# HGRN2 drain: two low weight halves move to GpSimd, and the order of TensorE and VectorE around them changes

**Profiler page.** One profiled execution on the slowest core, in us unless ns is written; L12 is line 12 of the kernel. 1 busy time (PEld: TensorE's weight loads), 2 busy tenths in 40 slices (PEclk: granted clock), 3 DMA queues, 4 the chain that ended last, 5 costly groups with the idle time before them and its releaser, 6 DMA issues.

```text
span 1414.2 us, 21998 instructions
## 1 busy us (share of the span) xinstructions
PE 1401.3 (99%) x8095; PEld 1193.8 (84%) x8095; DVE 989.0 (70%) x1730; ACT 664.3 (47%) x1115; POOL 101.1 (7%) x128
## 2 busy tenths in 40 slices
PE   9999999999999999999999999999999999999999
PEld 8888888798887878888878877899888988888878
DVE  7787788764667676766666677667656678777892
ACT  6343434353555565656565666554333433443440
POOL 2122211100000000000000000000000012122110
PEclk9999999999999999999999999999999999999999
DMA  6322223143222222222222221413334132322211
GB/s 187 90 69 76 64 60 87 57 124 114 75 75 76 75 75 75 74 74 74 74 75 75 75 74 31 132 51 104 90 90 118 51 86 62 89 69 74 81 46 60
DMA packets 211685, 113.42 MB, mean 80 GB/s; under 512 B 3743, under 2 KB 209889, under 8 KB 211602
## 3 DMA queue, kind: packets, MB, share of 16 engines
q1 hardware_dynamic: 211202, 112.02, 27.6%
q0 software_dynamic: 400, 0.28, 0.1%
HBM read 110.18 MB, written 2.10 MB: 79 GB/s over the span
## 4 chain that ended last, share of the span: by engine, by line
PE 93%; DVE 4%; ACT 2%; issue 1%; DMA 0%; POOL 0%; POOLq 0%; SPq 0%; DVEq 0%; ACTq 0%
PE ps L617 35%; PE ps L602 35%; PE scores L776 4%; PE scores L617 4%; PE scores L977 2%; PE ps L1008 2%; PE ps L991 2%; PE ps L957 2%; PE ps L805 1%; PE ps L631 1%; DVE w_lo L1679 1%; PE ps L807 1%; PE scores L794 1%; PE ps L816 0%; PE ps L1020 0%
## 5 line engine op out<-in xcount | busy, mean ns | idle before, releaser
L617 PE MATMUL ps<-w_hi,op_hi 128*128 128x512 f32 (+1 forms) x880 | 320.3, 364 | 2.5 <-DVE op_lo L1737 1.4
L602 PE MATMUL ps<-op_hi,w_hi 128*128 128x512 f32 (+1 forms) x800 | 319.5, 399 | 0.0
L617 PE MATMUL ps<-w_lo,op_hi 128*128 128x512 f32 (+1 forms) x880 | 309.4, 352 | 0.0
L617 PE MATMUL ps<-w_hi,op_lo 128*128 128x512 f32 (+1 forms) x880 | 308.8, 351 | 0.0
L602 PE MATMUL ps<-op_lo,w_hi 128*128 128x512 f32 (+1 forms) x800 | 305.7, 382 | 0.0
L602 PE MATMUL ps<-op_hi,w_lo 128*128 128x512 f32 (+1 forms) x800 | 304.6, 381 | 0.0
L1679 DVE TENSOR_TENSOR w_lo<-raw,w_hi 128x1024 fp32r<-128x1024 f32 x200 | 238.9, 1219 | 20.7 <-ACT w_hi L1198 20.6
L1198 ACT ACTIVATE w_hi<-raw 128x1024 fp32r<-128x1024 f32 x200 | 202.7, 1051 | 37.6 <-PE ps L617 13.0
L617 PEld LDWEIGHTS ps<-w_hi,op_hi 128*128 128x128 f32 x880 | 166.6, 189 | 26.7 <-issue 5.5
L617 PEld LDWEIGHTS ps<-w_lo,op_hi 128*128 128x128 f32 x880 | 166.4, 189 | 23.1
L577 POOL TENSOR_TENSOR scratch<-scratch 128x256 f32<-128x256 f32 x112 | 94.6, 844 | 1267.5 <-DVE scratch L1854 951.3
(11 more groups left out here) (217 smaller groups left out, 1853.2 us busy)
## 6 DMA issues: line engine op xcount, KB each, us to landing
raw<-in_b_w_in SPq DMA_DIRECT2D x80, 512.0 KB, 3.9
raw<-in_a_w_in SPq DMA_DIRECT2D x64, 512.0 KB, 4.2
raw<-in_c_w_in SPq DMA_DIRECT2D x24, 512.0 KB, 4.2
raw<-in_a_w_out SPq DMA_DIRECT2D x16, 512.0 KB, 4.0
raw<-in_b_w_out SPq DMA_DIRECT2D x8, 512.0 KB, 4.0
raw<-in_c_w_out SPq DMA_DIRECT2D x8, 512.0 KB, 5.0
xt<-in_x SPq DMA_DIRECT2D x4, 512.0 KB, 6.1
y<-in_norm_w SPq DMA_DIRECT2D x3, 512.0 KB, 4.4
```

The lines of the kernel that those rows point to most:

```text
L602: last = nc.tensor.matmul(bank, a, b, start=(k == 0 and p == 0), stop=(k == KT - 1 and p == 2))
L617: last = nc.tensor.matmul(bank, a, b, start=(k == 0 and p == 0), stop=(k == KT - 1 and p == 2))
```

**Old kernel.**

| what | value |
|---|---|
| median of 3 runs | 1416.39 us (1415.82 to 1420.12) |
| profiled execution | 1415.96 us, span 1414.2 us |
| PE (TensorE matmul) busy | 1401.3 us, 99% |
| DVE (VectorE) busy | 989.0 us, 70% |
| ACT (ScalarE) busy | 664.3 us, 47% |
| POOL (GpSimd) busy | 101.1 us, 7% |
| chain that ended last | PE 93%, DVE 4%, ACT 2%, issue 1% |
| L1679, DVE low half of a weight chunk, x200 | 238.9 us, 1219 ns each |
| L577, POOL key move, x112 | 94.6 us, 844 ns each |
| L1873, DVE query move, x112 | 57.9 us, 517 ns each |
| L776, PE quad scores, x384 | 70.4 us, 326 ns each |

**Computes.**

```python
def hgrn2_mixer(h, w_in, lower_bound, o_norm_w, w_out):
    q, f, inp_v, g = jnp.split(h @ w_in, 4, axis=-1)       # 8 heads of 128
    q = silu(q); k = (1 - lb) * sigmoid(-f); log_f = log(lb + (1 - lb) * sigmoid(f))
    def chunk_step(state, inp):                            # chunks of 64 tokens, per head
        qc, kc, vc, lc = inp
        b = jnp.cumsum(lc, axis=-2)
        decay = exp(where(causal, b[t] - b[s], NEG_BIG))
        o = einsum('tk,sk,tsk->ts', qc, kc, decay) @ vc + (qc * exp(b)) @ state
        ...
    _, o = lax.scan(chunk_step, state0, xs)
    y = rms_norm(o, o_norm_w) * silu(g)
    return y @ w_out

for layer in range(4):
    x = x + mixer(rms_norm(x, norm_w[layer]))
```

**Change tried.** GpSimd gets two instructions per drain, the subtraction that makes the low halves of output chunks 2 and 3, between its first key move and the wait for the first quad scores; it waits for the low half of chunk 1 and for the high half of each chunk. VectorE no longer makes these two, makes the low halves of y's parts 3, 4 and 5 after its second round of masks instead of part 3 after the first, and waits for four low halves before it makes those of chunks 4 to 6. TensorE computes gate step 5 after the first quad scores instead of before them, the third quad scores ahead of the tiles of step 3 instead of behind them, and the first tile of step 5 ahead of the turn of the keys.

```diff
--- before.py
+++ after.py
@@ -558,28 +558,36 @@
             pool.dma_start(slope[:], c_slopes).then_inc(s_const, 16)
             pool.dma_start(a_mask[:], c_masks).then_inc(s_mask, 16)
 
-            def layer_a(idx):
+            def layer_a(n, idx):
                 H0 = HEADS * idx
 
                 def body(j, par, proj, mix, end):
                     h = j * 2 + par + (H0 - 1)
                     prev = 1 - par
 
-                    def move_keys(n):
-
-                        m = 1 << n
+                    def move_keys(level):
+
+                        m = 1 << level
                         nb = S // (2 * m)
                         start = 2 * S - 2 * S // m
                         decay = a_t[:, prev, start:start + 2 * nb].rearrange("p (b u) -> p b u", u=2)[:, :, 1]
                         k = a_k[:, prev].rearrange("p (b u m) -> p b u m", u=2, m=m)[:, :, 0, :]
-                        if n:
-                            pool.wait_ge(keys_moved, h * LEVELS + n)
+                        if level:
+                            pool.wait_ge(keys_moved, h * LEVELS + level)
                         nc.gpsimd.tensor_tensor(k, k, decay.unsqueeze(2).to_broadcast([P, nb, m]),
                                                 ALU.mult).then_inc(keys_moved, 1)
 
                     if mix:
                         pool.wait_ge(qk_done, h + 1)
                         move_keys(0)
+                    if mix and not proj:
+                        pool.wait_ge(lo_done, OUT0[n] + 2)
+                        for c in (2, 3):
+                            pool.wait_ge(hi_done, OUT0[n] + c + 1)
+                            nc.gpsimd.tensor_tensor(w_lo[:, OUT_RING[c]], raw[:, (OUT0[n] + c) % RAW],
+                                                    w_hi[:, OUT_RING[c]].bitcast(F32),
+                                                    ALU.subtract).then_inc(lo_done, 1)
+                    if mix:
                         for r in range(len(QUADS)):
                             pool.wait_ge(g_ready, h * G_STEPS + 3 + r)
                             move_keys(2 * r + 1)
@@ -589,7 +597,7 @@
 
             for n in range(layers):
                 if n % 3 == 0:
-                    layer_a(n // 3)
+                    layer_a(n, n // 3)
 
 
         @block.tensor
@@ -870,21 +878,21 @@
                         scores(0)
                         scores(1)
                         turn_v()
-                        gate_bank(3, 4, 5)
+                        gate_bank(3, 4)
                         quad_scores(0)
-                        gate_bank(6, 7)
+                        gate_bank(5, 6, 7)
                         first_tile(0, 1)
                         quad_scores(1)
                         second_tile(0, 1)
                         first_tile(2)
                         second_tile(2)
+                        quad_scores(2)
                         first_tile(3)
                         second_tile(3)
-                        quad_scores(2)
                         first_tile(4)
                         second_tile(4)
+                        first_tile(5)
                         turn_k()
-                        first_tile(5)
                         second_tile(5)
                         turn_o()
                         states()
@@ -1971,8 +1979,6 @@
                         taken(1)
                         kept(1)
                         keep_pairs()
-                        split_lo_out(n, 2)
-                        split_lo_out(n, 3)
                         split_y(n, 0)
                         split_y(n, 1)
                     elif mix:
@@ -2029,9 +2035,9 @@
                             if r == 0:
                                 gate()
                                 split_y(n, 2)
+                            if r == 1:
+                                o_squares(h - 1)
                                 split_y(n, 3)
-                                o_squares(h - 1)
-                            if r == 1:
                                 split_y(n, 4)
                                 split_y(n, 5)
                             if r == 2:
@@ -2047,6 +2053,7 @@
                         split_products()
                     if mix and not proj:
                         split_y(n, 6)
+                        dve.wait_ge(lo_done, OUT0[n] + 4)
                         for c in (4, 5, 6):
                             split_lo_out(n, c)
                     if last_proj:
```

**Outcome.** About level: a run takes 0.41% more time than it did.

The kernel became slower: 1424.06 us (1423.52 to 1424.87, 9 executions) against 1417.69 us (1415.82 to 1420.18, 9 executions) for the kernel before on the same chip, ratio 1.0041, 95% interval 1.0032 to 1.0050. That is 5.8 us by the ratio and 6.4 us by the medians. The profiled execution took 1424.06 us with a span of 1422.3 us; the one before took 1415.96 us with a span of 1414.2 us, one of its quicker executions, so the two traces differ by 8.1 us. The kernel before varies with its clock: its executions take about 1416 us at full TensorE clock and up to 1420 us with a mean granted clock of 0.998, and the median lies between.

What follows compares the result with a forecast made beforehand. The prediction took TensorE (99% busy) to bound the kernel, so only drain holes could be won: 1.2 + 0.3 us per drain, 3.0 us in both, gave 1413.4 us, range 1411.4 to 1417.2.

Steps and rivals of the forecast that it cites:

- The two low halves leave VectorE: Ahead of the second quad scores: VectorE drops 2.38 us and, with the third split_y moved, would be ready about 3 us earlier.
- about 3.3 us a half: GpSimd's low halves in each drain: 1024 elements estimated linearly from key moves, so the halves end near 1357.8 us.
- The 0.76 us of a key move: GpSimd's move of 256 elements, taken as its time alone, against 1.17 us beside a busy VectorE.
- The holes are where the waits were before: Per drain, the second quad scores wait about 1 us instead of 2.3; the 0.6 us before the keys are turned goes.
- A hole costs its length: TensorE in both drains: the gain was summed from shortened waits only, 1.2 + 0.3 us per drain.
- The way to the other side: Both drains: mutual slowing, 4.6 us a half, second quad scores 1.6 us later, 1419 us; chance 0.06 of over 0.3% slower.
- The sign of the contention: GpSimd beside VectorE before the change: 1.17 us key moves and a 1.84 us split_y pair, read as hinting at mutual slowing.
- The ceiling of 5.1 us: TensorE's waits before the second quad scores (twice 2.3 us) and the turned keys (0.6 us), 0.36% of the time.
- the 3.0 us that the sum hoped for: Both drains together: 1.2 us before the second quad scores plus 0.3 us before the turned keys, per drain.

**Why the prediction was wrong.**

The prediction was 1413.4 us, in a range of 1411.4 to 1417.2 us; the kernel took 1424.06 us, slower than the kernel before by 0.41%. In each drain (the stretch in which the last head is mixed) TensorE makes three rounds of quad scores, the scores of two levels of blocks at a time; a hole is a stretch in which it stands still for one of them.

**The main cause.** While GpSimd runs a subtraction of 128x1024 elements, a VectorE product of two SBUF operands waits for its end. GpSimd's two instructions of 2.53 us each stretched VectorE's two products on the way to the first quad scores from 0.43 and 0.29 us to 2.50 and 2.32 us, and TensorE stood 4.2 us in each of the two drains. Behind these holes its granted clock (as a share of full speed) fell to 0.58 over 3.9 us and 0.50 over 5.6 us. With the holes filled by extra matmuls it stayed at 1.00 and the kernel took 3.4 us less. With the same GpSimd work cut into eight instructions of 128x256 the products took 0.84 and 0.72 us, TensorE stood 0.9 us there, and the kernel took 1415.87 us, no longer slower than the kernel before. With the halves back on VectorE and the new order kept it took 1416.82 us, no different from before; with the halves on GpSimd and the old order it was slower by 0.29%.

The Trainium skill, in "SBUF — State Buffer", sections "SBUF: two separate sides" and "Who interferes with whom", says that a VectorE instruction with two SBUF inputs contends with a GpSimd instruction that reads SBUF, and that whichever starts first holds the shared port pair for the whole instruction. The traces agree: the product that takes 0.43 us alone took 2.50 us beside the long instruction and 0.84 us beside the short ones, and masked copies with their data in PSUM took 0.75 us, against 0.73 us in the kernel before.

Point by point:

- *The two low halves leave VectorE, so VectorE is ready about 3 us earlier.* This is the step that failed. It took 2.38 us of work off VectorE and put at nothing what GpSimd's instructions would do to the work that stays. VectorE got 2.38 us lighter behind the first quad scores and lost 4.1 us ahead of them, in each drain.
- *GpSimd needs about 3.3 us a half, "with a little contention".* Mis-sized, and the contention was put on the wrong engine: GpSimd took 2.53 us, VectorE paid. The 0.76 us of a key move, from which it was scaled, was also not a time "alone": VectorE ran a reduction, a query move of 0.42 us and a masked copy beside that pair. The Trainium skill, "GPSIMD Engine Reference", section "Elementwise — side-by-side cycle accounting", gives a `tensor_tensor` of 2048 fp32 elements 1.96 times VectorE's time. The trace has 2.53 us against 1.22 us for the same subtraction of 1024 elements, 2.07 times, which is close to it.
- *The holes are where the waits were before: ahead of the second quad scores, where about 1 us would stay, and of the turned keys, where none would.* Both went, the first in part because TensorE came 4 us late to it: with GpSimd's work in pieces 0.55 us stood before the second quad scores and 0.50 us before the third, about what was forecast in all. The hole that decided opened before the first quad scores, a place that no wait of before had pointed to. VectorE had been ready only 0.6 us ahead of TensorE there; the new order, with one gate step less in front of it, made the hole 0.7 us longer (4.16 against 3.47 us).
- *A hole costs its length.* Not here. After 4.2 us of standing still TensorE had half its clock for up to 5.6 us. With each hole filled by 18 matmuls whose result nothing reads, the clock stayed at 1.00 and the kernel took 1420.66 us, so the clock cost 3.4 us, nearly as much as the 4.1 us by which the holes of both drains had grown.
- *The way to the other side: GpSimd and VectorE slow each other throughout, a half takes GpSimd 4.6 us, the second quad scores wait 1.6 us more per drain, 1419 us.* The pair of engines was right, the rest was not: a half took GpSimd 2.53 us, and the hole was elsewhere and larger. The sign of the contention was readable before: a key move of 0.76 us took 1.17 us and a pair of `split_y` (the low halves of y) 1.84 us instead of 1.28 us where they ran side by side. Beside GpSimd's short instructions of 0.7 to 1.2 us a product of 0.43 us took 0.4 us more, beside one of 2.53 us it took 2.1 us more: the cost grows with the length of the instruction.
- *The ceiling of 5.1 us.* It holds as a bound on what could be won from those waits. Of the 3.0 us that the sum hoped for, the move in pieces won 1.1 us of waits in the traces and 0.35 us in time, if executions with a granted clock of 1.000 are compared (median 1416.22 us before, 1415.87 us in pieces). The 2.2 us between the medians of all executions is mostly a loss of clock that it avoids, which the sum had not counted. The reordering alone gains nothing that can be measured.

**What to carry to other kernels.**

Before work moves to an idle GpSimd, list what VectorE runs in the same stretch. If it is a chain of short products of SBUF operands on the way to TensorE, each may wait for one whole GpSimd instruction, as the products of 0.43 and 0.29 us did here beside instructions of 2.53 us, so the length of the instruction, not its engine's idle time, is the price. Cut the work into pieces about as long as what it stands beside (here eight of 0.7 to 1.2 us), or let it run beside VectorE instructions that take their data from PSUM, as the masked copies here. A hole in a TensorE that is otherwise full should be priced by a trace at more than its length, as the clock may fall behind it: here 3.4 us came on top of holes that had grown by 4.1 us.

**What was not expected of the hardware.**

- A hole of 2.3 to 2.6 us may or may not cost clock: in the 29 executions of the kernel before that accompanied four of the experiments, 10 had a mean granted clock of 1.000 and took 1416.07 to 1416.57 us, and 19 had 0.998 or 0.999 and took 1417.59 to 1420.41 us. The kernel with GpSimd's work in pieces, whose longest wait for the quad scores is 0.9 us, took 1415.22 to 1416.31 us in ten executions, all at 1.000. That the old 2.3 us hole is what drops the clock in some executions fits this, but is not shown, as the traced execution of the kernel before kept its clock. With VectorE's masked copies put ahead of its two products a drop was traced: behind a hole of 2.62 us the clock was 0.54 over 3.7 us in layer 3, and behind an equal hole in layer 0 it stayed at 1.00.
- Filling the holes with matmuls whose result is thrown away made the kernel 3.4 us quicker than leaving them empty.
- GpSimd pays for pieces: eight took 7.01 us (724 to 1183 ns each) where two long ones took 5.00 us. How much of that is a fixed cost of each and how much is waiting for VectorE is not separated here. It made the first output tile no more than 0.2 us late.
